# Expert weight tiles in a ring of ten slots, loaded in order of use

### What is the reference?

```python
act = jax.nn.silu(t @ w1[e]) * (t @ w3[e])      # w1, w3: (16, 1024, 512)
y = y + comb[:, e:e + 1] * (act @ w2[e])        # w2: (16, 512, 1024)
```

### Which lines change?

The expert tiles are numbered in order of use, t = 0 to 47, and tile t goes to slot t mod 10 of one ring. The tenth slot consists of the token region (free once the normed tokens are stored to memory) and a piece that held the gathered tokens, which move elsewhere; a tile in it is loaded by two transfers. Tiles 0 to 7 are loaded where they were; tiles 8 and 9 wait for the store of the tokens and for the landing of the first gather, where the ninth tile before waited only for TensorE's transposes. Every later tile waits for the use of the tile ten before it. The loops over pairs on TensorE and SyncE are written out. The number of passes is loaded into a register before the experts on TensorE, ScalarE and VectorE, where it was loaded after them. Two semaphores of small parameters become one.

```diff
-MOE_SLOTS = ([3, 4, 0, 1, 2, 5], [6, 7, 8, 1, 2, 5])
-ALTERNATE = 3
+MOE_RING = (3, 4, 0, 1, 2, 5, 6, 7, 8, 9)
+MOE_TILES = 6 * (NE // 2)
+SPLIT = 9
...
+        def expert_tile(t):
+
+            w, k = (("w1", KD), ("w3", KD), ("w2", FT))[t % 6 // 2]
+            return MOE_RING[t % len(MOE_RING)], w, 2 * (t // 6) + t % 2, k
+
+        def tile_pieces(slot, k):
+
+            if slot != SPLIT:
+                return [(0, k, ring_tile(slot, k))]
+            k0 = 3 * k // 4
+            return [(0, k0, tok_r[:, 0:3 * D].rearrange("p (k n) -> p k n", k=k0)),
+                    (k0, k, mix_r[:, SLOT:SLOT + D].rearrange("p (k n) -> p k n", k=k - k0))]
...
-        Xg = part(mix_r, SLOT, D)
+        Xg = part(z_r, 1024, D)
...
-            def later_tiles(v0):
-
-                def stage(p, parity):
-                    for step, r in ((1, 0), (1, 1), (0, 3), (1, 2), (0, 4), (0, 5)):
-                        pair_tile(v0 + p + step, p + step, (parity + step) % 2, r)
-
-                with sp.Fori(0, PAIRS // 2 - 1) as h:
-                    stage(2 * h + 1, 1)
-                    stage(2 * h + 2, 0)
-                for r in range(ALTERNATE, 6):
-                    pair_tile(v0 + PAIRS - 1, PAIRS - 1, 1, r)
...
+            def load_expert(t):
+
+                slot, w, expert, k = expert_tile(t)
+                src = a[w][0, expert, :, :].rearrange("(p k) n -> p k n", p=P)
+                for k0, k1, piece in tile_pieces(slot, k):
+                    sp.dma_start(piece, src[:, k0:k1, :]).then_inc(landed[slot], 16)
+
+            def later_experts(n):
+
+                for t in range(len(MOE_RING), MOE_TILES):
+                    sp.wait_ge(unit_used, n * MOE_TILES + (N_UNITS + t - len(MOE_RING) + 1))
+                    load_expert(t)
...
-            expert_tile(0, 0, 5)
-            expert_tile(1, 1, 0)
-            expert_tile(1, 1, 1)
+            for t in range(5, 8):
+                load_expert(t)
             sp.wait_ge(h2t_ok, 6)
             sp.dma_start(h2_d[0:TP, :].rearrange("(i p) d -> p i d", p=P), h2_tok[:, 0:2, :]).then_inc(h2_st, 16)
             sp.dma_start(h2_d[TP:T, :], h2_tok[0:TS, 2, :]).then_inc(h2_st, 16)
-            sp.wait_ge(h2t_ps, 6)
-            expert_tile(1, 1, 2)
-            later_tiles(0)
+            sp.wait_ge(h2_st, 32)
+            sp.wait_ge(xg_ld, 16)
+            for t in range(8, 10):
+                load_expert(t)
+            later_experts(0)
...
-            whole_pass(0, 0, True)
+            slot_list(0, True)
+            slot_list(1)
             pe.wait_ge(route_ok, 1)
             passes = pe.value_load(npi[0:1, 0:1], min_val=1, max_val=MAXPASS)
+            gathered_turn(0)
+            for q in range(PAIRS):
+                experts(q, 0)
+            last_combine(PAIRS - 1)
```

More of the change, by code:

```diff
@@ L206, in hybrid_decoder_step @@
         b_ada, a_re, a_im = pc2[:, 0:48], pc2[:, 48:64], pc2[:, 64:80]
-        ld_x, ld_c, ld_par, ld_exp, ld_state, ld_bc, ld_rows, ld_wsm = (
-            sem(n) for n in ("ld_x", "ld_c", "ld_par", "ld_exp", "ld_state", "ld_bc", "ld_rows", "ld_w_small"))
+        ld_x, ld_c, ld_par, ld_exp, ld_state, ld_late, ld_rows = (
+            sem(n) for n in ("ld_x", "ld_c", "ld_par", "ld_exp", "ld_state", "ld_later", "ld_rows"))
         ld_h0 = [sem(f"ld_h0_{i}") for i in range(NH0)]
-        landed = [sem(f"ring_landed{i}") for i in range(NR + 4)]
+        landed = [sem(f"ring_landed{i}") for i in range(NR + 5)]
         unit_used = sem("unit_used")
@@ L276, in ring_tile, with tile_row, tile_landings @@
             return region[:, at:at + SLOT].rearrange("p (k n) -> p k n", k=k)
+        def expert_tile(t):
[7 more added lines that the diff above has]
+                    (k0, k, mix_r[:, SLOT:SLOT + D].rearrange("p (k n) -> p k n", k=k - k0))]
+        def tile_row(slot, kk, k):
+            return [piece[:, k - k0, :] for k0, k1, piece in tile_pieces(slot, kk) if k0 <= k < k1][0]
+        def tile_landings(t, n):
+            slot = MOE_RING[t % len(MOE_RING)]
+            in_pass = len(range(t % len(MOE_RING), MOE_TILES, len(MOE_RING)))
+            loads = n * in_pass + (t // len(MOE_RING) + 1 + (uses(slot) if slot < NR else 0))
+            return landed[slot], loads * (32 if slot == SPLIT else 16)
         def unit_tile(n, k):
@@ L371, in later_parameters @@
                 for name, t_ in (("dt_bias", dtb), ("a_log", alog)):
[L372 to L375, removed]
+                    load(t_[:, :], a[name].to_broadcast([P, H]), ld_late)
+                load(brt[:, :], a["b_router"].unsqueeze(0).to_broadcast([P, NE]), ld_late)
+                load(w_dt[:, :, :], a["w_in"][0, :, IN_DT:IN_DT + H].rearrange("(k p) n -> p k n", p=P), ld_late)
+                load(w_rt[:, :, :], a["w_router"].rearrange("(k p) n -> p k n", p=P), ld_late)
             for n in range(N_UNITS):
@@ L389, in _ @@
                     later_parameters()
[L391 to L402, removed]
-            def later_tiles(v0):
-                def stage(p, parity):
-                    for step, r in ((1, 0), (1, 1), (0, 3), (1, 2), (0, 4), (0, 5)):
-                        pair_tile(v0 + p + step, p + step, (parity + step) % 2, r)
-                with sp.Fori(0, PAIRS // 2 - 1) as h:
-                    stage(2 * h + 1, 1)
-                    stage(2 * h + 2, 0)
-                for r in range(ALTERNATE, 6):
-                    pair_tile(v0 + PAIRS - 1, PAIRS - 1, 1, r)
-            for r in range(5):
-                sp.wait_ge(unit_used, max(n for n in range(N_UNITS) if n % NR == MOE_SLOTS[0][r]) + 1)
-                expert_tile(0, 0, r)
+            def load_expert(t):
[7 more added lines that the diff above has]
+                    load_expert(t)
+            for t in range(5):
+                sp.wait_ge(unit_used, max(n for n in range(N_UNITS) if n % NR == MOE_RING[t]) + 1)
+                load_expert(t)
             sp.wait_ge(unit_used, U_OUT)
@@ L437, in _ @@
                 with sp.Fori(1, passes) as n:
[L438 to L442, removed]
+                    sp.wait_ge(unit_used, n * MOE_TILES + N_UNITS)
+                    for t in range(len(MOE_RING)):
+                        load_expert(t)
+                    later_experts(n)
             sp.wait_ge(fin_cp, 6)
@@ L660, in _ @@
                 tile(t)
-            pe.wait_ge(ld_wsm, 32)
+            pe.wait_ge(ld_late, 80)
             pe.wait_ge(par_ok, 2)
@@ L979, in _, with tile_wait @@
             last.then_inc(pos_ps, 1)
[L981 to L985, removed]
+            def tile_wait(t, n):
+                landings, count = tile_landings(t, n)
+                pe.wait_ge(landings, count)
             def slot_list(v, first=False):
@@ L1011, in combine, with up, experts @@
                     mm(ps[:, CMB_BANKS[j], 0:T], y_e[:, j * P:(j + 1) * P], pT[:, :], True, True).then_inc(cmb_ps, 1)
-            def up(v, wi, half):
-                ring_wait(v, 2 * wi, half)
-                ring_wait(v, 2 * wi + 1, half)
+            def up(q, n, wi):
+                for e in range(2):
+                    tile_wait(6 * q + 2 * wi + e, n)
                 for k in range(KD):
                     for e in range(2):
-                        w = ring_tile(MOE_SLOTS[half[1]][2 * wi + e], KD)
-                        last = mm(ps[64 * e:64 * e + 64, 2 + wi, :], Xe[:, k, 64 * e:64 * e + 64], w[:, k, :], k == 0, k == KD - 1)
+                        w = tile_row(expert_tile(6 * q + 2 * wi + e)[0], KD, k)
+                        last = mm(ps[64 * e:64 * e + 64, 2 + wi, :], Xe[:, k, 64 * e:64 * e + 64], w, k == 0, k == KD - 1)
                         if k == KD - 1:
                             last.then_inc(unit_used, 1)
-            def experts(v, half, prev, following, listed):
+            def experts(q, n):
+                v = n * PAIRS + q
                 pe.wait_ge(xe_ok, 2 * v + 2)
-                up(v, 0, half)
-                up(v, 1, half)
-                if prev:
+                up(q, n, 0)
+                up(q, n, 1)
+                if q:
                     pe.wait_ge(ye_ok, 2 * v)
@@ L1034, in experts @@
                 pe.wait_ge(act_ok, v + 1)
-                pe.wait_ge(list_ok, v + 2 if following else v + 1)
+                pe.wait_ge(list_ok, v + (2 if q < PAIRS - 1 else 1))
                 for f in range(FT):
@@ L1038, in experts @@
                 last.then_inc(aT_ps, 1)
-                if prev:
+                if q:
                     combine(v - 1, 4, KD)
                     pe.wait_ge(cmb_ok, 8 * v + 5)
-                if following:
+                if q < PAIRS - 1:
                     gathered_turn(v + 1)
                 pe.wait_ge(aT_ok, v + 1)
-                if listed:
+                if q < PAIRS - 2:
                     slot_list(v + 2)
-                ring_wait(v, 4, half)
-                ring_wait(v, 5, half)
+                for e in range(2):
+                    tile_wait(6 * q + 4 + e, n)
                 for nh in range(2):
```

(30 more changed lines are left out.)

### Where does the old version spend its time?

The page is one execution under the profiler, slowest core; times in us unless marked ns, Lnnn a source line. Parts: engine busy times, 40 slices in busy tenths (PEclk is TensorE's granted clock), DMA queues, the critical chain, the costliest instruction groups (busy, mean ns, idle before and its releaser), DMA issues. The chain is left out here.

```text
span 757.6 us, 9019 instructions
## 1 busy us (share of the span) xinstructions
PE 666.2 (88%) x3377; PEld 416.9 (55%) x3377; DVE 372.4 (49%) x950; ACT 140.8 (19%) x286; POOL 114.7 (15%) x180
## 2 busy tenths in 40 slices
PE   4899796999999899899999998769999878897993
PEld 3476575676767686456657775723434434343442
DVE  1599997577889344566563224521213213032045
ACT  4221223101001232222220013211111011011014
POOL 1000000479886022003000000010000000000000
PEclk9989897799999999788689999559999999999996
DMA  8989333032333510969445434948999999999701
GB/s 287 348 265 332 110 111 112 9 112 112 111 112 112 181 51 0 358 231 346 147 146 186 169 112 181 417 186 355 425 426 425 429 427 428 429 427 429 290 3 64
DMA packets 63658, 178.00 MB, mean 235 GB/s; under 512 B 9748, under 2 KB 27876, under 8 KB 57472
## 3 DMA queue, kind: packets, MB, share of 16 engines
q1 hardware_dynamic: 43716, 162.71, 55.4%
q10 hardware_dynamic: 18748, 10.54, 4.8%
q0 software_dynamic: 1152, 4.19, 1.4%
HBM read 170.04 MB, written 7.39 MB: 234 GB/s over the span
## 5 line engine op out<-in xcount | busy, mean ns | idle before, releaser
L556 PE MATMUL psum<-projection_region,ring 128*128 128x288 f32 x768 | 200.6, 421 | 13.3 <-ACT projection_region L1106 7.9
L556 PEld LDWEIGHTS psum<-projection_region,ring 128*128 128x128 f32 x768 | 149.1, 197 | 62.2 <-issue 21.1
L556 PE MATMUL psum<-ring,gate_region 128*64 128x512 f32 x448 | 142.8, 604 | 14.4 <-DMA mixer_region<-in_w 9.7
L1394 DVE TENSOR_TENSOR gate_region<-gate_region,psum 128x288 f32<-128x288 f32 (+1 forms) x16 | 12.0, 750 | 185.0 <-PE psum L556 161.7
L556 PEld LDWEIGHTS psum<-ring,gate_region 128*64 128x64 f32 x448 | 45.3, 139 | 83.0 <-issue 77.7
L1106 ACT ACTIVATE gate_region<-psum 128x512 f32<-128x512 f32 (+2 forms) x65 | 35.8, 564 | 291.0 <-PE psum L556 180.3
L556 PE MATMUL psum<-mixer_region,gate_region 128*64 128x512 f32 x256 | 84.1, 594 | 0.0
L540 POOL TENSOR_TENSOR gate_region<-group_key 128x1 f32<-128x1 f32 x8 | 1.5, 193 | 267.0 <-DVE gate_region L1922 158.7
L556 PE MATMUL psum<-mixer_region 128*32 128x256 f32 (+3 forms) x136 | 37.7, 489 | 0.5 <-PE psum L556 0.3
L1394 DVE TENSOR_TENSOR projection_region<-psum,mixer_region 128x256 f32<-128x256 f32 x64 | 27.1, 423 | 19.8 <-PE psum L556 14.8
L556 PEld LDWEIGHTS psum<-mixer_region,gate_region 128*64 128x64 f32 x256 | 27.5, 137 | 16.9 <-issue 16.9
(11 more groups left out here) (247 smaller groups left out, 816.7 us busy)
## 6 DMA issues: line engine op xcount, KB each, us to landing
ring<-in_w SPq DMA_DIRECT2D x28, 2048.0 KB, 18.3
mixer_region<-in_w SPq DMA_DIRECT2D x16, 2048.0 KB, 21.4
ring<-in_w_ada SPq DMA_DIRECT2D x12, 2048.0 KB, 9.8
ring<-in_w_in SPq DMA_DIRECT2D x10, 2048.0 KB, 8.9
projection_region<-in_w SPq DMA_DIRECT2D x4, 2048.0 KB, 25.9
ring<-in_w_glu SPq DMA_DIRECT2D x2, 2048.0 KB, 8.0
ring<-in_w_out_a SPq DMA_DIRECT2D x2, 2048.0 KB, 9.0
ring<-in_w_out SPq DMA_DIRECT2D x2, 2048.0 KB, 9.4
```

Of the source, the lines that this page charges most:

```text
L556: return nc.tensor.matmul(out, lhsT, rhs, start=first, stop=last, skip_group_check=True)
L1394: return v.tensor_tensor(out, x, y, op)
```

### How fast was the old version?

| | before |
|---|---|
| median of 3 runs (lowest to highest) | 757.49 us (756.2 to 760.93) |
| the profiled execution, its time | 759.36 us |
| its span | 757.6 us |
| TensorE matmul busy | 666.2 us (88%) |
| DMA, mean over the span | 235 GB/s |
| queue of SyncE's and ScalarE's transfers (q1) | 162.71 MB |
| queue of the eight gathers (q0) | 4.19 MB |

### What was expected?

Transfers were taken to bound the kernel where the change acts, at 427 GB/s. About 17 us from an earlier last second projection plus half a microsecond of register load gave 740 us, range 734 to 750.

### Did it help?

The kernel now needs 1.6% less time.

The changed kernel takes 746.72 us (744.77 to 751.28, four runs) beside 757.45 us (756.2 to 760.93, four runs) before: a ratio of 0.9837, with a 95% interval from 0.9803 to 0.9871. It is 10.7 us faster, where 17.5 were forecast; the time lies inside the forecast range.

A forecast was written before the change was run, and what follows sets the result against it.

The forecast's parts named there:

- Main cause: End of the experts' stage: loading in order of use lets the eighth pair's second projection start near 709 instead of 726.1 us.
- Deeper ring: Start of the experts' loads: eight tiles loaded ahead instead of nine, two more starting when the first gather lands, at 500.91 us.
- the transfers' own time: Experts' loads: 40 tiles and seven gathers, 87.6 MB at 427 GB/s, take 205 us; the last tile lands near 708.
- Gather sooner: First gather, before the experts: lands perhaps 2 us sooner than 500.91 because one tile less is queued before it.
- TensorE's need below the transfers' time: Experts' pairs: TensorE needs about 26.9 us a pair, under the transfers' 30.6.
- The way to the slower side: Unrolled expert pairs: instruction fetches behind full queues cost 7 us a pair less 3.7 slack, about 766 us; slower 0.04.
- The tail: After the eighth pair's second projection: unchanged, but for half a microsecond of VectorE's register load no longer at the end.
- The sum: Whole kernel: about 17 us go, plus half a microsecond from VectorE's register load, giving 740 us.

### Why was the prediction right in direction and short in size?

**Main cause, right.** The tiles in order of use leave less work behind the last landing that TensorE waits for; that is the main cause of the gain. The forecast said so in its own terms: it let the transfers run full from the first gather's landing on, and with the tiles in order of use it put only the last groups of matmuls and the combining between the landing of tile 45 (the second w3 tile of the eighth pair, tiles counted from 0 in order of use) and the eighth pair's second projection. The runs show it. In the kernel before, the last landing that TensorE waited for was w2 of the seventh pair, at 700.67 us; that pair's second projection and the whole eighth pair stood behind it, and 56.93 us followed. After the change it is tile 45, and 42.28 us follow. With only the last stage of the changed kernel put back in the old order, six tiles in other places and the transfers as full as before, 56.06 us follow again and 8.0 of the 12.0 us of the experts' stage are lost (754.6 us beside 760.5 of the kernel before). With the old order for all later tiles the time is that of the kernel before, 761.7 beside 761.2 us, although ten slots and written-out loops stay.

**Deeper ring, a smaller part.** The forecast counted the two tiles that start when the first gather lands in the same sum. With nine slots in order of use the kernel keeps 8.3 of the 12.0 us, and the tail behind the last landing is the same 42.3 us. The tenth slot, with tiles 8 and 9 filling the transfers between the gather and the first release, makes the other 3.7 us between single traces; the times (ratios of 0.9884 and 0.9837 to the kernel before, with overlapping intervals) agree but don't settle it. What the single ring does for the order is more than its size: when the kernel before, with one fixed slot for each w2 tile, loaded just its last stage in order, it got 4.4 us. There the transfers fell to 254 GB/s while the next tile waited for a release; that is read from the trace of one execution of 768.79 us, 12 us above its median, so the size of this hole is not settled.

**The step that was short: the transfers' own time.** The forecast divided 87.6 MB by the full rate of 427 GB/s and had 205 us. Counted from the first gather's landing at 500.91 us it put the last tile at 708, 207 us after it (2 us more than the division, for which it gives no reason), and tile 45 at 698, 197 us after it. The trace has them at 716.94 - 504.85 = 212.1 and 707.22 - 504.85 = 202.4 us: 5 us later than forecast, and 7 us more than the division. The rate was right (the last four tiles of 2.097 MB land 4.83 to 4.89 us apart), the start was not: tile 10, the third after the gather, landed 21.9 us after it, where the division has 16.0 us for three tiles and the second gather between them. The transfers issued first show it (KB each and us to landing; tile 8, then the two parts of tile 9, then tile 10):

```profile
projection_region<-in_w SPq DMA_DIRECT2D x1, 2048.0 KB, 8.6
...
tok_region<-in_w SPq DMA_DIRECT2D x1, 1536.0 KB, 13.0
...
mixer_region<-in_w SPq DMA_DIRECT2D x1, 512.0 KB, 14.4
...
ring<-in_w SPq DMA_DIRECT2D x1, 2048.0 KB, 9.9
```

Tile 8, issued at 504.92 us when the transfers had run empty, took 8.63 us to land instead of 4.89: 3.7 us that the division doesn't hold. Tile 10 had to wait for the first release and was issued at 516.82, while tile 9 landed at 505.77 + 14.4 = 520.2; the next landing came 6.5 us later instead of 4.9, another 1.6 us. What the forecast lacked is a term for the start: a first transfer's whole time and the wait for the first release. The windows show the same as 325, 387 and 392 GB/s in the first 19 us. The Trainium skill ("DMA: Bandwidth & Descriptors", section "Anatomy of one DMA — SWDGE (gpsimd) path") gives about 2.0 us plus the bytes at 436 GB/s for a transfer that GpSimd issues, which for 2.097 MB makes an estimate of 6.8 us. The tiles here are issued by SyncE: tile 8 took 8.63 us in the changed kernel, and in the kernel before the first tile after the gap took 8.15 us. For them the measurement decides; only the rate of back-to-back tiles, 429 GB/s, is near the page's.

**Gather sooner: not in this trace.** The forecast hoped for perhaps 2 us with one tile less queued before the gather, but did not put them into the sum. The gather landed 14.95 us after the tokens' store before and 15.00 after. The store took 9.9 us to land instead of 8.8, so the gather that waits for it was issued 0.9 us later, and it took 4.67 us instead of 5.50. Over all traces the hope is not refuted: the four kernels with no tile between the store and the gather have 14.2 to 15.2 us, the three with one have 14.95, 15.6 and 16.8; 1 us or so may be got.

**TensorE's need below the transfers' time: right.** The forecast had 26.9 us a pair for TensorE against 30.6 for the transfers. With half of every later tile left out of the transfers, TensorE runs at 26.53 us a pair without a wait for weights and the experts' stage takes 251.64 us: the changed kernel's 259.65 still pay 8.0 us to landings.

**The way to the slower side: no.** If TensorE had to fetch the instructions of the written-out loops behind the full queues, it was to cost 7 us a pair, a price that no row gave. In the changed kernel's chain three pairs in a row take 26.53 us each, the same as with half tiles, and the queue of instructions (q8) moved 0.48 MB in the whole execution, 0.44 before.

**The tail: right.** The forecast had the rest behind the last second projection unchanged, but for half a microsecond of VectorE's register load that no longer stands there. The end of the span comes 23.5 us after the last second projection, 24.4 before: 0.9 us less.

**The sum.** Of the 6.8 us that are missing, 5.5 lie in the experts' stage (12.0 instead of 17.5), nearly all of it the later landings. The other 1.3 lie between the gain of the stage, taken from one trace of each kernel, and that of the medians. Ahead of the stage no work was changed, yet its start varied from 479.0 to 489.9 us between the seven profiled executions used here. The traces show where that lies: the same 2313 matmuls ahead of the store kept TensorE busy for 432.1 us in the execution that started earliest (mean granted clock 0.93) and for 441.3 us in the one that started latest (0.91). Why the clock differs there stays open. So the time landed inside the range with a gain of about 60% of the one forecast.

### What carries over to other kernels?

In this kernel the transfers are full (some 425 GB/s) and the compute is only a little below them (26.5 of 30.6 us a pair). There waits saved in the middle gave nothing by themselves: with only the last stage back in the old order six pairs ran without a wait for weights, and 8.0 of the 12.0 us were lost all the same. What counted is how much work is left behind the last landing, so load in order of use up to the end. An order of use needs slots that come free in that order, here one ring for all tiles; with one fixed slot for each w2 tile, the last stage in the same order got 4.4 us where the ring got 10.7. When a sum of transfers starts from an empty queue, add the first transfer's whole time to landing (8.63 us here), not its share of the bytes (4.9), and any wait for the first release.

### What was not expected of the hardware?

TensorE's clock fell after some waits of a few microseconds late in a busy stage, which cost time on top of the wait. In the changed kernel TensorE stood 3.94 us for tile 39; the granted clock then went from full speed (2.4 GHz) to half (1.2 GHz), and one matmul from 0.61 to 1.06 us (the mean granted clock of a stretch is the third number from the end of its row):

```profile
678.00 0.61 PE L567 MATMUL psum<-projection_region,gate_region 128*64 128x512 f32 x1 [3.94 <-DMA mixer_region<-in_w]
...
680.28 1.06 PE L567 MATMUL psum<-projection_region,gate_region 128*64 128x512 f32 x1
```

```profile
676.00:680.00 4.00, 2.00 (x8) 0.87 (x10) 0.00 (x0) 0.00 (x0) 0.00 (x0) 0.90 0.99 422
680.00:684.00 4.00, 4.00 (x14) 1.41 (x12) 0.00 (x0) 0.00 (x0) 0.00 (x0) 0.67 1.01 430
```

There the loss did not set the end, since TensorE came early enough to wait again, 1.29 us for tile 45. With tile 8 let go early a wait of 2.7 us stood before the last waited landing, and the same 40 matmuls took 10.92 us at a mean granted clock of 0.57 over the first 4 us, instead of 9.22: more than the sooner landing had brought. The length of the wait alone doesn't tell whether the clock falls: earlier in that same trace TensorE stood 2.98 us for tile 39, and the granted clock stayed at 1.00 and the matmuls at 0.59 us.
